# A hybrid decoder trunk on 8 cores: retention's rotation spread over ScalarE, VectorE and GpSimd

**Profile.** The page is one execution under the profiler, slowest core; times in us unless marked ns, Lnnn a source line. Parts: engine busy times, 40 slices in busy tenths (PEclk is TensorE's granted clock), DMA queues, the critical chain, the costliest instruction groups (busy, mean ns, idle before and its releaser), DMA issues.

```text
span 3222.5 us, 56549 instructions; the slowest of 8 cores (3203.7 to 3222.5 us)
## 1 busy us (share of the span) xinstructions
PE 2801.8 (87%) x16719; PEld 1378.5 (43%) x17032; DVE 2028.8 (63%) x5048; ACT 1198.5 (37%) x2298; POOL 819.0 (25%) x761
## 2 busy tenths in 40 slices
PE   0779689898998989899898898989899898989997
PEld 0344344444444444444444444444444444444443
DVE  0772592856748485674938558394866849485573
ACT  0432332424344252444434243342534334253432
POOL 1214123232222323222231222223222222322222
PEclk9989899999999999999999999999999999999998
DMA  7559868667553543625354253544535353443533
GB/s 160 145 126 211 225 163 209 198 158 236 159 203 115 175 169 112 234 101 205 124 177 155 100 210 118 179 154 152 183 121 213 106 188 142 164 172 120 194 108 118
DMA packets 98683, 523.85 MB, mean 163 GB/s; under 512 B 11776, under 2 KB 13824, under 8 KB 71488
## 3 DMA queue, kind: packets, MB, share of 16 engines
q1 hardware_dynamic: 92488, 474.78, 42.8%
q0 software_dynamic: 4928, 45.12, 8.7%
q10 hardware_dynamic: 968, 0.31, 0.1%
HBM read 507.56 MB, written 80.28 MB: 182 GB/s over the span
## 4 chain that ended last, share of the span: by engine, by line
PE 55%; DVE 20%; issue 14%; DMA 5%; ACT 3%; POOL 2%; SPq 1%; DVEq 1%; ACTq 0%; POOLq 0%
PE ps L69 52%; DVE f L84 4%; DMA x<-x 3%; PE ps L72 2%; DVE h L90 2%; DVE sm L84 2%; ACT p L75 1%; POOL f L87 1%; DVE sm L96 1%; DVE f L90 1%; SPq L111 1%; DVE y L87 1%; DVE c L84 1%; DVE sm L87 1%; DMA ringA<-w_packed 1%
## 5 line engine op out<-in xcount | busy, mean ns | idle before, releaser
L69 PE MATMUL ps<-hT,ringA 128*128 128x512 bf16 x7550 | 1793.4, 387 | 70.2 <-DMA ringA<-w_bf 8.8
L69 PEld LDWEIGHTS ps<-hT,ringA 128*128 128x128 bf16 x7808 | 752.9, 99 | 956.1 <-issue 141.5
L90 DVE SCALAR_TENSOR_TENSOR f<-tm,ps 128x512 f32<-128x512 bf16 (+1 forms) x408 | 267.0, 657 | 672.7 <-PE ps L69 667.1
L75 ACT ACTIVATE tm<-ps 128x512 bf16<-128x512 f32 (+1 forms) x408 | 232.9, 572 | 925.4 <-PE ps L69 914.4
L84 POOL TENSOR_TENSOR c<-f 128x512 bf16<-128x512 f32 x256 | 330.3, 1290 | 417.5 <-DVE f L84 188.4
L69 PE MATMUL ps<-c,ringB 128*128 128x512 bf16 x1515 | 357.6, 379 | 2.7 <-POOL c L84 1.0
L75 ACT ACTIVATE p<-ssb,sm 128x256 bf16<-128x256 f32 (+2 forms) x520 | 256.1, 497 | 144.9 <-DVE sm L90 106.1
L84 DVE TENSOR_TENSOR f<-ps,rot 64x512 f32<-64x512 f32 (+1 forms) x384 | 264.4, 688 | 9.8 <-DMA rot<-c_rot 0.3
L87 POOL TENSOR_SCALAR f<-u,wcv 128x512 f32<-128x512 bf16 x64 | 100.6, 1572 | 648.1 <-DVE sm L84 237.7
L84 POOL TENSOR_TENSOR f<-f 128x512 f32<-128x512 f32 (+1 forms) x136 | 163.9, 1205 | 381.7 <-DVE f L90 381.6
L75 ACT ACTIVATE f<-ps 128x512 f32<-128x512 f32 (+1 forms) x204 | 116.3, 571 | 365.1 <-PE ps L69 225.3
(11 more groups left out here) (122 smaller groups left out, 2643.0 us busy)
## 6 DMA issues: line engine op xcount, KB each, us to landing
ringA<-w_bf SPq DMA_DIRECT2D x150, 1024.0 KB, 6.2
ringA<-w_bf SPq DMA_DIRECT2D x120, 768.0 KB, 4.6
ringB<-w_bf SPq DMA_DIRECT2D x60, 768.0 KB, 5.5
x<-x SPq DMA_DIRECT2D x64, 512.0 KB, 8.7
x<-xs SPq DMA_DIRECT2D x64, 512.0 KB, 7.9
ringB<-w_bf SPq DMA_DIRECT2D x30, 1024.0 KB, 6.7
xs<-x SPq DMA_DIRECT2D x32, 512.0 KB, 3.5
out<-x SPq DMA_DIRECT2D x32, 512.0 KB, 3.1
```

The source lines that it names most:

```text
L69: self.calls.append(lambda e: e.matmul(*a, **k))
L75: self.calls.append(lambda e: e.activation(*a, **k))
L90: self.calls.append(lambda e: e.scalar_tensor_tensor(*a, **k))
```

**Old kernel.**

| | before |
|---|---|
| median of 3 runs | 3408.19 us (3229.39 to 3484.42) |
| profiled execution | 3224.06 us, span of the slowest core 3222.5 us |
| TensorE busy | 2801.8 us, 87% of the span |
| VectorE busy | 2028.8 us, 63% |
| ScalarE busy | 1198.5 us, 37% |
| GpSimd busy | 819.0 us, 25% |
| cores' spans, granted clock | 3203.7 to 3222.5 us, 0.966 to 0.974 |

**Computes.**

```python
def rotate(t, pos):
    # t: (B, Lp, H, D), H = 4, D = 128; half-split pairing
    ...
    t1, t2 = t[..., :half].astype(jnp.float32), t[..., half:].astype(jnp.float32)
    return jnp.concatenate([t1 * cos - t2 * sin, t1 * sin + t2 * cos], axis=-1).astype(t.dtype)

def retention(q, k, v, valid, pos):
    q = rotate(q, pos)
    k = rotate(k, pos) * (RET_HEAD_DIM ** -0.5)
    ...
    o = (inner + cross).astype(jnp.float32)
    mu = jnp.mean(o, axis=-1, keepdims=True)
    var = jnp.mean(jnp.square(o - mu), axis=-1, keepdims=True)
    o = (o - mu) * lax.rsqrt(var + GN_EPS)                # per-head group norm
    return o.reshape(B, Lp, RET_WIDTH).astype(q.dtype)

def hybrid_layer(x, ...):
    h = rms_norm(x, g_pre)
    proj = h @ w_in                                       # 1024 -> 8448
    ya = sliding_window_attention(...) * silu(ag)
    yr = retention(...) * silu(rg)
    yc = short_conv_mixer(...) * silu(cg)
    # each branch 512 -> 1024, sigmoid gates, sum, 1024 -> 1024
    return x + rms_norm(mixed, g_post)
```

**Change tried.** Per head, ScalarE copies the two halves out of PSUM, swapped, into B; VectorE multiplies the bank by the cosine into A; GpSimd multiplies B by the sine table in place, and GpSimd or VectorE adds. The signs of the sine table are swapped, since it now meets the swapped halves. The copies and the cosine product list the bank as written, which puts them one after the other. The same holds for the three copies of the attention's k. The group norm's scaling may go to GpSimd (estimate 0.5 us) or to VectorE (0.8 us).

```diff
--- before.py
+++ after.py
@@ -456,7 +456,7 @@
     ang = (pos[None, :] * theta[:, None]).astype(np.float32)
     cos = np.cos(ang).astype(np.float32)
     sin = np.sin(ang).astype(np.float32)
-    rot = np.stack([np.concatenate([cos, cos], 0), np.concatenate([sin, -sin], 0)], axis=1)
+    rot = np.stack([np.concatenate([cos, cos], 0), np.concatenate([-sin, sin], 0)], axis=1)
     lg = np.array(LG)
     i = np.arange(128, dtype=np.float64)
     cf = np.zeros((128, 528), np.float32)
@@ -944,11 +944,11 @@
             dst = kTm if c.meta else kT
             o = 0 if c.meta else 128
             n = c.W
-            yield copy_alts(dst.t[:, 0, o:o + n], ps.t[:, 0:n], n, [ps.b], [dst.b])
+            yield copy_alts(dst.t[:, 0, o:o + n], ps.t[:, 0:n], n, [ps.b], [dst.b, ps.b])
             W.hit(c.kv_ok)
-            yield copy_alts(dst.t[64:128, 1, o:o + n], ps.t[0:64, 0:n], n, [ps.b], [dst.b])
+            yield copy_alts(dst.t[64:128, 1, o:o + n], ps.t[0:64, 0:n], n, [ps.b], [dst.b, ps.b])
             W.hit(c.kv_ok)
-            yield copy_alts(dst.t[0:64, 1, o:o + n], ps.t[64:128, 0:n], n, [ps.b], [dst.b])
+            yield copy_alts(dst.t[0:64, 1, o:o + n], ps.t[64:128, 0:n], n, [ps.b], [dst.b, ps.b])
             W.hit(c.kv_ok)
             W.put(ps)
 
@@ -980,20 +980,28 @@
             W.hit(c.carried)
             W.hit(c.kv_ok)
 
+        def copy_alts_p(d0, s0, ps, n):
+            return act(lambda e, B: e.copy(out=B.t[d0:d0 + 64, 0:n], in_=ps.t[s0:s0 + 64, 0:n]), n, [ps.b], [], (f_p,))
+
+        def copy_alts_q(B, d0, s0, ps, n):
+            return act(lambda e: e.copy(out=B.t[d0:d0 + 64, 0:n], in_=ps.t[s0:s0 + 64, 0:n]), n, [ps.b], [B.b])
+
         def ev_rot(c, h, ps, dst, tok):
             tb = rotm if c.meta else rot
             n = c.W
             yield c.rot_ok
+            (B,) = yield copy_alts_p(64, 0, ps, n)
+            yield copy_alts_q(B, 0, 64, ps, n)
             (A,) = yield dve(lambda e, A: e.tensor_tensor(out=A.t[:, 0:n], in0=ps.t[:, 0:n], in1=tb.t[:, 0, 0:n], op=ALU.mult),
-                             n, [ps.b, tb.b], pools=(f_p,))
-            (B,) = yield dve(lambda e, B: e.tensor_tensor(out=B.t[64:128, 0:n], in0=ps.t[0:64, 0:n], in1=tb.t[0:64, 1, 0:n], op=ALU.mult),
-                             n, [ps.b, tb.b], pools=(f_p,))
-            yield dve(lambda e: e.tensor_tensor(out=B.t[0:64, 0:n], in0=ps.t[64:128, 0:n], in1=tb.t[64:128, 1, 0:n], op=ALU.mult),
-                      n, [ps.b, tb.b], [B.b])
+                             n, [ps.b, tb.b], [ps.b], pools=(f_p,))
             W.put(ps)
+            yield Req([("pool", lambda e: e.tensor_tensor(out=B.t[:, 0:n], in0=B.t[:, 0:n], in1=tb.t[:, 1, 0:n], op=ALU.mult),
+                        t_pool(n))], [B.b, tb.b], [B.b])
             W.hit(c.rot_done)
             yield Req([("pool", lambda e: e.tensor_tensor(out=dst.t[:, h, 0:n], in0=A.t[:, 0:n], in1=B.t[:, 0:n], op=ALU.add),
-                        t_pool(n))], [A.b, B.b], [dst.b])
+                        t_pool(n)),
+                       ("dve", lambda e: e.tensor_tensor(out=dst.t[:, h, 0:n], in0=A.t[:, 0:n], in1=B.t[:, 0:n], op=ALU.add),
+                        t_dsb(n) + 0.9)], [A.b, B.b], [dst.b])
             W.put(A, B)
             W.hit(tok)
 
@@ -1471,10 +1479,11 @@
             yr = yield Alloc(y_p)
             for h in range(4):
                 k = b * 4 + h
-                yield dve(lambda e, h=h, k=k: e.tensor_scalar(
-                    out=yr.t[0:r, h * 128:(h + 1) * 128], in0=o.t[0:r, h * 128:(h + 1) * 128],
-                    scalar1=st.t[0:r, 2 * k:2 * k + 1], scalar2=mv.t[0:r, 16 + k:17 + k], op0=ALU.subtract, op1=ALU.mult),
-                    64, [o.b, st.b, mv.b], [yr.b])
+                def gn(e):
+                    e.tensor_scalar(out=yr.t[0:r, h * 128:(h + 1) * 128], in0=o.t[0:r, h * 128:(h + 1) * 128],
+                                    scalar1=st.t[0:r, 2 * k:2 * k + 1], scalar2=mv.t[0:r, 16 + k:17 + k],
+                                    op0=ALU.subtract, op1=ALU.mult)
+                yield Req([("pool", gn, 0.5), ("dve", gn, 0.4 + 0.4)], [o.b, st.b, mv.b], [yr.b])
             W.put(o)
             W.hit(left)
             yield c.rg_ok
```

**Predicted.** VectorE was taken to bound the stretch with attention and rotation; of TensorE's 15 us per chunk about half, 8 us x 16 = 130 us, comes off 3224 us, about 3100. Predicted 3105 us, range 3040 to 3205.

**Outcome.** New time over old: 1.0176, so slower.

The changed kernel took 1.0176 times the time of the kernel before, with a 95% interval of 1.0137 to 1.0215. It took 3284 to 3293 us against 3228 to 3229 us. Every ratio is of executions in which neither die took over 1% longer than the other at a lower clock; the medians over all executions, 3368 us against 3421 us of before, mix in the others, which occur with either kernel. The profiled execution took 3288.97 us and answers to the 3224.06 us of before.

What follows compares the result with a forecast made beforehand.

Steps and rivals of the forecast that it cites:

- GpSimd's term: Stretch with attention and rotation: GpSimd gains 128 products (162 us) and 256 scalings (115 us), 17 us per chunk.
- The test of room: Same stretch: GpSimd's added 17 us per chunk on top of 15 to 20 of 90 does not fill it up.
- VectorE sets the pace: Stretch with attention, rotation, retention, convolution: VectorE, busy 83.1 or 80.3 of 90 us, limits; TensorE loses about 15 per chunk.
- counting half: Longer chain per head, ScalarE's in-order queue with exponentials, chained small operations: only 8 us per chunk counted, 130 us in all.
- A term that came out smaller: VectorE in that stretch loses two products per head and most scalings: 11 to 16 of its 80 us per chunk.
- the other side: GpSimd's two steps per head queue up, delay retention: 3 us lost per chunk, about 3270 us; over 2% slower: 0.08.

**Why the prediction was wrong.**

It forecast 3105 us, 4% faster, on this ground: in about 90 of 190 us per chunk VectorE was busy over 80 us and TensorE lost 15, so VectorE set the pace, and moving 11 to 16 us of its work away would give about half of that, 8 us per chunk, back. The kernel took 1.0176 times as long.

**Main cause.** The group norm's scaling moved from VectorE to GpSimd, where it takes 826 ns instead of 376. A chunk needs 16 of them just before the transposes that read them. Their time grew from 6.1 to 12.4 us per chunk, and from the first one's start to the last one's end it was 14.4 us instead of 9.9 (medians on core 5); TensorE, which works in order, waited for them. With this part of the change alone the kernel took 1.028 times the time of before (1.0255 to 1.0305); with the rotation split alone it took 0.9961 (0.9937 to 0.9984). When each scaling was run twice on VectorE, with nothing added on GpSimd and the order kept, the kernel took 3350 us where the fastest execution of the kernel before took 3229, and 3337 when all scalings were put on GpSimd in that order. So a longer row of scalings is enough, whichever engine makes it. In the changed kernel the waits of these transposes went from 23 to 59 us, and low clock added to them: while the convolution's projections ran, TensorE was at 1.2 GHz for 5.7 us per chunk, before for 1.3. The engine of the scalings accounts for about 1.3%; the order that the scheduler made along with it cost a further 0.9%, in a way that stays open.

**The step that failed first: GpSimd's term.** The prediction priced a scaling on GpSimd at 0.45 us, from the 1572 ns of a 512-column instruction scaled down to 128 columns. The durations do not scale so: 128 columns took 792 ns in the median, 512 took 1567. The two forms are not quite the same, but a line through both has about 530 ns that do not depend on the columns, an estimate. The kernel's own scheduler makes the same mistake with 0.5 us, and a second one with 0.8 us for VectorE, where the trace has 0.376: both push the scaling to the wrong engine. By its own account the change should have ended 46 us earlier on TensorE (3257 against 3303 us), all of it from the rotation split: with the split alone its account ends at 3257 too, with only the scalings free at 3302. The split gave about 13 us, and the scalings, which it valued at 1 us, cost 2.8%.

**The test of room was the wrong test.** The prediction added 17 us of work to GpSimd's 15 to 20 of 90 and found that it does not fill up. That was so, 27 us of 90 in the changed kernel. But the scalings do not spread over 90 us. They become ready together, when the last variance is known, and TensorE soon needs them. In a stretch in which the kernel with only that part changed ran the convolution's last projections, GpSimd was busy for all of 15.2 us.

**The step behind the gain: "VectorE sets the pace".** This failed too. With the rotation split and the order of instructions of before, VectorE's busy time during the projections of attention and retention fell by 9.6 us per chunk (72.7 to 63.1), and that stretch stayed at 91.7 us against 91.4; the whole kernel took 1.0007 times as long (0.9994 to 1.0020). TensorE waited 51 us for VectorE's product in the rotation's PSUM bank before, and 26 us for ScalarE's copy out of it then, on one core. But its waits at the attention's steps, from scores to exponentials to transposes and output, rose from 43 to 77 us. The split replaced three reads of the bank of 0.69 us on one engine by two of 0.58 and one of 0.68 on two engines, still one after the other, and ScalarE took the copies between its exponentials, which is the burden that the prediction named and paid for by counting half. Nothing was left of the half. Whether VectorE's time was worth nothing, or was worth something that the copies on ScalarE took back, is not separated. With a new order the split gave 0.4%.

**A term that came out smaller.** VectorE was to lose 11 to 16 us per chunk. It lost 8: 129 us in all. The two products and most of the scalings did leave it, but 26 of the rotation's sums came back to it (31.5 us), and some of its instructions that read two tiles from SBUF grew longer, the 128x4 addition of the sink by 25 us in all.

**What was right.** The prediction named the other side in part: GpSimd's steps queue up and delay retention and its transposes, 3270 us. That this is near the measured time is luck: it blamed the rotation's product and sum, and these did not slow the kernel. The rotation's copies on ScalarE (585 ns expected, 580 measured) and its product on GpSimd (1267 and 1333) cost what they were priced at.

**What to carry to other kernels.**

A high busy share, even 98% of a stretch, is no proof that an engine limits it: ask what the waiting engine waits for, and whether moving work shortens that chain or lengthens another link of it. Before moving short instructions to an engine, price one of just that size there: on GpSimd 128 columns cost half of what 512 did here, not a quarter. And when a cost model picks the engine and fixes the order, a wrong cost acts twice: here 1.3% by the engine and 0.9% by the order.

**What the runs showed of the hardware that was not expected.**

Some of VectorE's small instructions are held up by GpSimd. On core 5 of the changed kernel the 128x4 addition of the sink took, sorted by overlap in the trace, 161 ns in the median when no GpSimd instruction overlapped it (74 of them) and 893 ns when one did (54 of them), at most 1224 ns, about the length of one GpSimd sum. Its mean rose from 231 to 425 ns with the rotation's products on GpSimd. The Trainium skill, "SBUF — State Buffer", section "Who interferes with whom", says that a VectorE instruction with two inputs in SBUF contends with a GpSimd instruction that reads SBUF, while a reduction on this chip never does. The trace agrees: the addition has both inputs in SBUF, and the maximum over 512 columns took 674 ns in the median with a GpSimd instruction beside it (107 of them) and 676 ns without one (133). It was not what made the change slow: with the rotation split alone the addition's mean was 443 ns, and that kernel was 0.4% faster than before.

TensorE's clock fell after short waits with short bursts between them. With only the scalings free to move, TensorE stood idle for 3.65 us, made four transposes in 0.38 us and stood idle again for 0.50 us, and part of the matmuls that followed ran at the lower level; the granted clock of those 15.2 us was 0.89. In the same stretch with all scalings on GpSimd it was 0.80, and TensorE's busy time was 10.08 us where the kernel before has 8.25 us for one matmul fewer. So a wait can cost more than its own length: per chunk that kernel lost 6.9 us, 5.1 of them idle and the other 1.8 busy time of the same matmuls.
